# Filler products of a row of ones between the first steps of TensorE in a one-core decoder layer

## The chip, the cores and the metric

The kernel runs on one core of a Trainium2 chip. The time is the device time of one execution in microseconds (us); the figure to compare is the median of several executions. One further execution was taken with the hardware profiler, and all rows below come from it.

## The reference

One decoder layer over 256 tokens of width 1024: a mixer (windowed attention with three dilations, and a gated short convolution), cross-attention to 256 memory tokens, and a sparse expert network with 32 experts. What the change touches is the very first step, the norm of the input and its product with the first weight matrix:

```
def rms_norm(x, g):
    xf = x.astype(jnp.float32)
    y = xf * lax.rsqrt(jnp.mean(xf * xf, axis=-1, keepdims=True) + EPS)
    return (y * g.astype(jnp.float32)).astype(x.dtype)

def hybrid_mixer(u, w_in, ...):
    proj = u @ w_in
    ...

u = rms_norm(h, norm_mix[l])                      # h = x at first
h = h + hybrid_mixer(u, w_in[l], ...)
u = rms_norm(h, norm_cross[l]);  h = h + memory_cross_attention(...)
u = rms_norm(h, norm_moe[l]);    h = h + moe_ffn(...)
return rms_norm(h, norm_final)
```

## The kernel before

Each engine has its own hand-written program, and the engines meet at named semaphores. An engine works through its program strictly in order; nothing is reordered by a planner.

**The head of the program.** SyncE issues the loads: the two 128-row tiles of x (L397), the 128x128 identity `ident` (L398), then six pieces of `w_in`, 1 MB each (L400), then small vectors. ScalarE issues the load of the gain row `g_row` (L946). TensorE first spreads the gain over 128 partitions: two products of a row of ones (`ones_row`, one partition, 128 columns) with half of `g_row` (512 columns) into PSUM banks 0 and 1 (L528). ScalarE squares each tile of x and sums it (L951), VectorE and ScalarE make the reciprocal root, and VectorE writes the normed and gained tile to `normed` (L1190; in the profile this tile lies in `qk`). TensorE transposes each normed tile in eight 128x128 blocks to banks 4 and 5, or 6 and 7 (L521, in `turn_normed`).

**Splitting in two parts.** The projections work with a high and a low part of each operand in fp32r. ScalarE copies the high part of a weight piece in two halves (L958, `high`) and of the transposed x (L964, one tile of 128 tokens each); VectorE subtracts to get the low parts (L1197 and L1204). ScalarE's order is: piece 0, x tile 0, x tile 1, then piece 1.

**The projections.** A unit is 256 output columns: 48 matmuls of 128x256. The first unit (L561, `first_unit`) runs in three passes of 16: high by high, low weights by high x, high weights by low x. All later units (L550, `project_cut`) alternate the parts. ScalarE copies each result out of PSUM (L944) when its unit is done, and splits the piece for the unit after next when the unit that used its place is done.

**Behind it.** The units go on through attention and the output projections, the loads of later pieces wait for the places to come free, and so do the loads of the expert weights, which are 2 MB each (L378 to L380) and go on to the end.

**PSUM.** Bank 3 is not used by anything until the attention scores.

Of the kernel before, what the change touches and what calls it, by code (L numbers as in the profile page):

```python
# [46 lines left out]
P = 128  # L47
T, D = 256, 1024
TT = T // P
DC = D // P  # L50
# [59 lines left out]
def build(nc, io):  # L110
    ctx = ExitStack()
    with ctx:
# [3 lines left out]
        def sem(name):  # L116
            return ctx.enter_context(nc.semaphore(name))
# [10 lines left out]
        ident = const[:, C_IDENT:C_IDENT + P]  # L128
# [30 lines left out]
        normed = flat_qk[:, 0:TT * D].rearrange("p (a d) -> p a d", a=TT)  # L159
# [9 lines left out]
        g_row = gates[0:1, :, :, :].rearrange("p a c t -> p (a c t)")[:, 0:D]  # L169
        ones_row = gates[0:1, :, :, :].rearrange("p a c t -> p (a c t)")[:, D:D + P]  # L170
# [71 lines left out]
        def bank(b, lo=0, n=512):  # L242
            return ps[:, b * 512 + lo:b * 512 + lo + n]
# [35 lines left out]
        s_sq, s_var, s_std, s_nrm, s_trn, s_xT = (sem(n) for n in (  # L279
            "sumsq_ready", "var_ready", "std_ready", "normed_ready", "normed_turned", "xT_ready"))  # L280
# [65 lines left out]
        def wide_piece(piece):  # L346

            return piece.rearrange("p c n -> p (c n)").rearrange("p (c n) -> p c n", c=4)
# [162 lines left out]
        def _(pe):  # L511
# [4 lines left out]
            def turn_normed(k):  # L516

                for tt in range(TT):
                    pe.wait_ge(s_nrm, TT * k + tt + 1)
                    for c in range(DC):  # L520
                        last = nc.tensor.transpose(bank(4 + 2 * tt, c * P, P), normed[:, tt, c * P:(c + 1) * P], ident)  # L521
                    last.then_inc(s_trn, 1)
# [4 lines left out]
            for half in range(2):  # L527
                last = nc.tensor.matmul(bank(half), ones_row, g_row[:, half * 512:(half + 1) * 512], start=True, stop=True)  # L528
            last.then_inc(s_gain_spread, 1)
            pe.wait_ge(s_ident, 16)  # L530
            turn_normed(0)

            PARTS = ((0, 0), (0, 1), (1, 0))
            HIGH, LOW = PARTS[:2], PARTS[2:]
# [108 lines left out]
            for m in range(U_ATTN, U_CONV):  # L643
                pe.wait_ge(s_lo, 2 * m + 2)
                for j in range(4):
                    for c in range(4):
                        for wp, xp in PARTS:
                            last = nc.tensor.matmul(  # L648
                                bank(4 + 2 * (m - U_ATTN), j * T, T),
                                wide_piece(cut[:, m % 2, wp, :, :])[:, c, j * P:(j + 1) * P], ya_part[xp][:, c, :],  # L650
                                start=(c == 0 and wp + xp == 0), stop=(c == 3 and wp == 1))
# [37 lines left out]
            for tt in range(TT):  # L689
                for m in range(MH):  # L690
                    last = nc.tensor.matmul(bank(2 + 2 * tt, m * T, T), qcT[:, m, tt * P:(tt + 1) * P], kmT[:, m, :],
                                            start=True, stop=True)
                    if m % 2:
                        last.then_inc(s_cs, 1)
            for tt in range(TT):
                for m in range(MH):
                    if m % 2 == 0:
                        pe.wait_ge(s_cn, 2 * tt + m // 2 + 1)
                    for b in range(TT):
                        last = nc.tensor.transpose(bank((6, 2)[tt], (m * TT + b) * P, P),  # L700
                                                   pc[:, tt, m, b * P:(b + 1) * P], ident)
                last.then_inc(s_ct, 1)
            for tt in range(TT):
                pe.wait_ge(s_cpt, tt + 1)
                for m in range(MH):
                    for b in range(TT):
                        last = nc.tensor.matmul(bank(tt, m * P, P), vm[:, b, m * MHD:(m + 1) * MHD],
                                                pcT[:, tt, m, b, :], start=(b == 0), stop=(b == TT - 1))
# [862 lines left out]
```

## Time and profile before

| | us |
|---|---|
| median of 3 executions | 1317.25 |
| the 3 executions | 1315.02 to 1317.62 |
| the profiled execution | 1315.82 |
| its span in the trace | 1314.0 |
| busy in the span: TensorE matmul / VectorE / ScalarE | 1245.4 / 396.6 / 272.3 |
| DMA | 467.50 MB, mean 356 GB/s |

The span is the stretch from the first to the last recorded instruction; 1.8 us of the profiled execution lie outside it. Times in rows are counted from the span's start. A 32-bit product of TensorE appears in the records as several: one product of 512 columns in the source is two MATMUL records (two products on L528 are "x4"), and a transpose is one record. The recorded duration of a matmul covers its way through the array too, so several overlap: the pace is read from start to start, or from a stretch divided by its count.

### The profile page before, as it was taken

Reading aid. Unit: us, or ns where it says so; the run is one execution under the profiler, and the core shown is the slowest. Engines: PE = TensorE matmul, PEld = TensorE weight load, DVE = VectorE, ACT = ScalarE, POOL = GpSimd, SP = SyncE. Lnnn points to the kernel's source line nnn. Section 1 sums busy time; section 2 is a strip of 40 time slices with the busy share of each in tenths; the row PEclk is TensorE's granted clock in tenths of the full one; section 3 lists DMA queues with packets and bytes.
Section 4 is the critical chain, followed back from the end, with each engine's and each line's share of the span. In section 5 each row is a group of like instructions: output and inputs, shape, how many; then the busy total and the mean of one; then the engine's idle time right before and its main releaser. Section 6 shows DMA issues by size and latency. Waiting matters only on the chain.

```text
span 1314.0 us, 16974 instructions
## 1 busy us (share of the span) xinstructions
PE 1245.4 (95%) x7214; PEld 685.9 (52%) x7214; DVE 396.6 (30%) x623; ACT 272.3 (21%) x397; POOL 8.2 (1%) x26
## 2 busy tenths in 40 slices
PE   8999999999999999999999999999989999999986
PEld 7999999999863333333333333333333333333332
DVE  4446666676541121111211111211111111211112
ACT  4445555645430101001010000010000000100001
POOL 0000000100000000000000000000000000000000
PEclk9999999999999999999999999999999999999999
DMA  9654454476678999999999999999999999999995
GB/s 327 221 192 129 161 161 161 148 254 224 279 297 346 390 428 430 426 426 428 429 428 428 430 428 427 429 428 428 429 429 427 428 430 428 428 429 428 428 428 233
DMA packets 86994, 467.50 MB, mean 356 GB/s; under 512 B 5693, under 2 KB 59141, under 8 KB 62374
## 3 DMA queue, kind: packets, MB, share of 16 engines
q1 hardware_dynamic: 86484, 465.66, 87.0%
q0 software_dynamic: 464, 1.18, 0.3%
q8 instruction: 35, 0.57, 0.2%
q14 instruction: 9, 0.07, 0.0%
q10 hardware_dynamic: 2, 0.00, 0.0%
HBM read 465.78 MB, written 1.05 MB: 355 GB/s over the span
## 4 chain that ended last, share of the span: by engine, by line
PE 59%; DMA 35%; DVE 3%; ACT 1%; issue 1%; DVEq 0%; SPq 0%; ACTq 0%
PE ps L821 27%; PE ps L550 22%; DMA ring<-in_w_exp_up 13%; DMA ring<-in_w_exp_gate 13%; DMA slot<-in_w_exp_up 5%; DMA slot<-in_w_exp_gate 3%; PE ps L788 2%; PE ps L870 1%; PE ps L714 1%; DVE gates L1483 1%; DVE xg L1463 1%; ACT gates L1125 1%; PE ps L648 1%; PE ps L812 1%; PE ps L587 1%
## 5 line engine op out<-in xcount | busy, mean ns | idle before, releaser
L821 PE MATMUL ps<-ring,xg 128*64 128x512 f32 x1520 | 343.9, 597 | 21.9 <-DMA ring<-in_w_exp_gate 17.2
L821 PEld LDWEIGHTS ps<-ring,xg 128*64 128x64 f32 x1520 | 102.4, 136 | 232.1 <-issue 181.8
L821 PE MATMUL ps<-ring,gates 128*64 128x512 f32 x768 | 171.5, 595 | 11.0 <-ACT gates L1125 11.0
L550 PE MATMUL ps<-xT_hi,cut 128*128 128x256 f32 x992 | 178.6, 280 | 0.0
L1197 DVE TENSOR_TENSOR cut<-ring,cut 128x1024 fp32r<-128x1024 f32 x108 | 127.4, 1222 | 101.0 <-ACT cut L958 101.0
L550 PEld LDWEIGHTS ps<-xT_hi,cut 128*128 128x128 f32 x992 | 152.2, 188 | 1.2 <-issue 0.7
L550 PE MATMUL ps<-xT_lo,cut 128*128 128x256 f32 x496 | 122.8, 280 | 0.0
L1123 ACT ACTIVATE gates<-gates 128x512 f32<-128x512 f32 x32 | 20.2, 632 | 484.8 <-DVE gates L1479 484.8
L958 ACT CAST cut<-ring 128x1024 fp32r<-128x1024 f32 x108 | 107.8, 1048 | 59.3 <-PE ps L550 57.1
L821 PEld LDWEIGHTS ps<-ring,gates 128*64 128x64 f32 x768 | 53.2, 137 | 112.4 <-issue 95.7
L550 PEld LDWEIGHTS ps<-xT_lo,cut 128*128 128x128 f32 x496 | 93.3, 188 | 0.0
L1483 DVE TENSOR_SCALAR gates<-ps 128x512 f32<-128x512 f32 x32 | 22.1, 692 | 226.7 <-PE ps L821 226.7
L1125 ACT COPY gates<-ps 128x512 f32<-128x512 f32 x32 | 18.8, 586 | 343.2 <-PE ps L870 343.2
L1470 DVE COPY gates<-ps 128x512 f32<-128x512 f32 x32 | 22.1, 692 | 220.0 <-PE ps L821 220.0
L1381 DVE TENSOR_SCALAR bias_of<-const 128x128 fp32r<-128x128 f32 x33 | 9.5, 287 | 239.5 <-PE ps L821 239.5
L834 PE MATMUL ps<-gates,spreadT 64*128 64x512 f32 x264 | 65.6, 615 | 0.9 <-DVE gates L1470 0.9
L788 PEld LDWEIGHTS ps<-pick,nh_hi 128*128 128x128 f32 x256 | 49.0, 191 | 26.0 <-issue 26.0
L821 PE MATMUL ps<-slot,xg 128*64 128x512 f32 x240 | 54.5, 596 | 6.4 <-DMA slot<-in_w_exp_gate 5.0
L788 PE MATMUL ps<-pick,nh_hi 128*128 128x128 f32 x256 | 60.5, 282 | 0.0
L821 PE MATMUL ps<-qk,xg 128*64 128x512 f32 x264 | 60.3, 598 | 0.0
L788 PE MATMUL ps<-pick,nh_lo 128*128 128x128 f32 x256 | 58.8, 275 | 0.0
L788 PEld LDWEIGHTS ps<-pick,nh_lo 128*128 128x128 f32 x256 | 49.1, 192 | 0.0
(245 smaller groups left out, 1165.0 us busy)
## 6 DMA issues: line engine op xcount, KB each, us to landing
ring<-in_w_exp_up SPq DMA_DIRECT2D x49, 2048.0 KB, 35.4
ring<-in_w_exp_down SPq DMA_DIRECT2D x48, 2048.0 KB, 34.5
ring<-in_w_exp_gate SPq DMA_DIRECT2D x46, 2048.0 KB, 33.0
ring<-in_w_in SPq DMA_DIRECT2D x30, 1024.0 KB, 5.2
qk<-in_w_exp_gate SPq DMA_DIRECT2D x9, 2048.0 KB, 32.9
slot<-in_w_exp_up SPq DMA_DIRECT2D x8, 2048.0 KB, 34.3
qk<-in_w_exp_down SPq DMA_DIRECT2D x8, 2048.0 KB, 33.3
slot<-in_w_exp_down SPq DMA_DIRECT2D x8, 2048.0 KB, 35.3
```

Source lines behind the costliest of these rows:

```text
L550: last = nc.tensor.matmul(bank(b, j * T, T), s_, m_, start=(c == 0 and wp + xp == 0), stop=(c == DC - 1 and wp == 1))
L587: last = nc.tensor.matmul(bank(2 + GROUPS * u + g, at, keys), qk[rs, 0, g, i, qs], qk[rs, 1, g, i, 0:keys], start=True, stop=True)
L648: last = nc.tensor.matmul(bank(4 + 2 * (m - U_ATTN), j * T, T), wide_piece(cut[:, m % 2, wp, :, :])[:, c, j * P:(j + 1) * P], ya_part[xp][ ...
L788: last = nc.tensor.matmul(bank(6, c * 2 * SLOTS, 2 * SLOTS), part[:, tt, cs], pick[:, tt, :, :], start=(tt == 0 and part is nh_hi), stop=( ...
L821: last = nc.tensor.matmul(bank(b)[half * SLOTS:(half + 1) * SLOTS, :], w0(part, j), row(s, j)[:, half * 512:(half + 1) * 512], start=(bias ...
L834: last = nc.tensor.matmul(bank(2 * tt + half), spreadT[rs, tt, :], y_sb[rs, :], start=False, stop=False, skip_group_check=True)
L958: nc.scalar.copy(cut[:, k, 0, cs, :], src[:, cs, :]).then_inc(s_hi, 1)
L1123: nc.scalar.activation(act_s, act_g, ACT.Sigmoid, scale=ALPHA).then_inc(s_sig, 1)
L1125: nc.scalar.copy(hdnT, bank(6).rearrange("p (j s) -> p j s", j=4)).then_inc(s_hT, 1)
L1197: nc.vector.tensor_tensor(cut[:, k, 1, cs, :], src[:, cs, :], cut[:, k, 0, cs, :].bitcast(F32), ALU.subtract).then_inc(s_lo, 1)
L1470: nc.vector.tensor_copy(y_sb, bank(7)).then_inc(s_ysb, 1)
L1483: ins = nc.vector.tensor_scalar(act_l, bank(5), -LIMIT, LIMIT, ALU.max, ALU.min)
```

## The change

Behind the two products that spread the gain, TensorE gets filler products: the row of ones with the first half of the gain row, written to bank 3, where nobody reads them. Two of them stand ahead of the transposes of tile 0 (behind the wait for the identity), one between the transposes of tile 0 and of tile 1, and two behind those of tile 1, ahead of the first unit. The transposes themselves, their waits and their signals stay as they are; the loop of `turn_normed(0)` is written out to make room.

```
             for half in range(2):
                 last = nc.tensor.matmul(bank(half), ones_row, g_row[:, half * 512:(half + 1) * 512], start=True, stop=True)
             last.then_inc(s_gain_spread, 1)
+            def keep_warm(count):
+
+                for _ in range(count):
+                    nc.tensor.matmul(bank(3), ones_row, g_row[:, 0:512], start=True, stop=True, skip_group_check=True)
+
             pe.wait_ge(s_ident, 16)
-            turn_normed(0)
+            keep_warm(2)
+            for tt in range(TT):
+                pe.wait_ge(s_nrm, tt + 1)
+                for c in range(DC):
+                    last = nc.tensor.transpose(bank(4 + 2 * tt, c * P, P), normed[:, tt, c * P:(c + 1) * P], ident)
+                last.then_inc(s_trn, 1)
+                keep_warm(1 + tt)
```

TensorE's program before, from its start to the first unit (one row is a run of like instructions; `qk` is where `normed` lies, `gates` where the rows of ones and gain lie, the waits are the semaphores' names):

```order
1 L528 MATMUL ps<-gates 128x512 [waits mix_gain_loaded,ones_written]
2 L528 MATMUL ps<-gates 128x512
3 L521 MATMUL ps<-const,qk 128x128 [waits normed_ready,ident_loaded]
4 L521 MATMUL ps<-const,qk 128x128 x7
5 L521 MATMUL ps<-const,qk 128x128 [waits normed_ready]
6 L521 MATMUL ps<-const,qk 128x128 x7
7 L561 MATMUL ps<-xT_hi,cut 128x256 [waits x_hi_ready,hi_parts_ready]
```

The same place of TensorE's program after the change (the transposes are now on L540, the first unit on L572, the filler on L533):

```order
1 L528 MATMUL ps<-gates 128x512 [waits mix_gain_loaded,ones_written]
2 L528 MATMUL ps<-gates 128x512
3 L533 MATMUL ps<-gates 128x512 [waits ident_loaded]
4 L533 MATMUL ps<-gates 128x512
5 L540 MATMUL ps<-const,qk 128x128 [waits normed_ready]
6 L540 MATMUL ps<-const,qk 128x128 x7
7 L533 MATMUL ps<-gates 128x512
8 L540 MATMUL ps<-const,qk 128x128 [waits normed_ready]
9 L540 MATMUL ps<-const,qk 128x128 x7
10 L533 MATMUL ps<-gates 128x512 x2
11 L572 MATMUL ps<-xT_hi,cut 128x256 [waits x_hi_ready,hi_parts_ready]
```

Five products are added, and the identity's wait has moved from the transposes to the first filler product. No other engine's program changes.

## Rows read from the trace of the kernel before

**Rows 1.** The chain that ended last, 2 to 60 us: start, length, what.

```profile
2.12 6.93 DMA ring<-in_w_in
...
9.07 1.99 ACT cut L958 x2
11.06 0.38 ACT xT_hi L964
...
11.87 1.02 ACT xT_hi L964
12.89 0.14 issue
13.03 7.75 PE ps L561 x48
20.78 39.27 PE ps L550 x335
```

**Rows 2.** The same chain further on: one later unit.

```profile
131.14 5.62 PE ps L550 x48
```

**Rows 3.** Stretches of L561: length, PE busy (matmuls started), granted clock, DMA share, GB/s.

```profile
16.40:16.80 0.40, 0.40 (x4) 1.00 1.08 340
16.80:17.20 0.40, 0.40 (x3) 1.00 1.12 353
17.20:17.60 0.40, 0.40 (x6) 1.00 1.10 346
```

**Rows 4.** Timeline of the head: start, length, engine, line, what, idle before.

```profile
1.65 0.42 SPq L398 DMA_DIRECT2D const<-in_const  x1
2.31 3.75 PE L528 MATMUL ps<-gates 1*128 1x512 f32 x4 [2.31 <-DMA gates<-in_norm_mix]
6.24 1.28 DVE L1190 SCALAR_TENSOR_TENSOR qk<-h,small,ps 128x1024 f32<-128x1024 f32 x1
7.67 3.69 PE L521 MATMUL ps<-const,qk 128*128 128x128 f32 x16 [1.61 <-DVE qk L1190]
8.05 1.28 DVE L1190 SCALAR_TENSOR_TENSOR qk<-h,small,ps 128x1024 f32<-128x1024 f32 x1
12.42 2.35 DVE L1204 TENSOR_TENSOR xT_lo<-ps,xT_hi 128x1024 fp32r<-128x1024 f32 x2
```

**Rows 5.** Single instructions by line: ns min/median/max, first and last start.

```profile
L528 PE MATMUL ps<-gates x3: 1056/1056/1056, 3.3 to 5.0; 1*128 1x512 f32 x3
L521 PE MATMUL ps<-const,qk x16: 421/421/467, 7.7 to 10.9; 128*128 128x128 f32 x16
L521 PE MATMUL ps<-const,qk x32: 272/272/273, 276.9 to 326.8; 128*128 128x128 f32 x32
L561 PE MATMUL ps<-xT_hi,cut x32: 276/415/553, 13.0 to 18.6; 128*128 128x256 f32 x32
L700 PE MATMUL ps<-const,gates x16: 272/273/330, 355.9 to 358.7; 128*128 128x128 f32 x16
```

**Rows 6.** The DMA view of 0 to 30 us: KB, median us to landing.

```profile
const<-in_const SPq DMA_DIRECT2D x1, 64.0 KB, 4.3
```

**Rows 7.** The timeline of TensorE at later places (columns as in rows 4).

```profile
276.93 1.91 PE L521 MATMUL ps<-const,qk 128*128 128x128 f32 x16
355.91 3.06 PE L700 MATMUL ps<-const,gates 128*128 128x128 f32 x16 [1.78 <-DVE gates L1355]
...
362.38 7.03 PE L714 MATMUL ps<-ring,v 128*128 128x512 f32 x16
```

**Rows 8.** Waits of ScalarE, 20 to 120 us: us in total, times, longest.

```profile
ACT qk L944 <- PE ps L550: 34.4, 11, 3.2
ACT v L944 <- PE ps L550: 19.2, 6, 3.2
```

**Rows 9.** All engines by stretch: PE, PEld, DVE, ACT, POOL, clock, DMA share, GB/s.

```profile
330.00:340.00 10.00, 10.00 (x87) 10.00 (x86) 6.09 (x5) 6.06 (x7) 0.00 (x0) 1.00 0.11 21
350.00:360.00 10.00, 7.38 (x43) 5.90 (x44) 8.05 (x19) 7.41 (x20) 0.00 (x0) 1.00 1.01 431
390.00:400.00 10.00, 10.00 (x53) 4.28 (x54) 3.99 (x18) 0.87 (x2) 2.15 (x4) 1.00 0.24 66
```

**Rows 10.** The chain near the end.

```profile
1249.53 3.68 PE ps L821 x16
...
1253.22 35.42 DMA ring<-in_w_exp_up
...
1288.69 3.68 PE ps L821 x16
```

## The prediction

> **What bounds the kernel now.** I read the chain of waits first, since the change lies in the first 13 us and can only matter there if those are on the chain. They are [rows 1]: the first weight piece lands at 9.05, ScalarE splits it until 11.06, then makes the high part of the two x tiles until 12.89, and TensorE starts the first unit at 13.03. The transposes are not on this chain. Both tiles are turned by 11.36 (7.67 + 3.69) [rows 4], before ScalarE wants the second at 11.87. So the start at 13.03 is set by the load and by ScalarE, and no filler can pull it forward.
>
> From 13.03 on the chain is TensorE alone: 7.75 us for the 48 matmuls of the first unit, then unit after unit without a gap. A later unit of the same 48 matmuls takes 5.62 us [rows 2]. The 2.13 us between the two are the whole prize. Where they lie is seen in short stretches [rows 3]: until about 17.0 three or four matmuls of 256 columns start in 0.4 us, from 17.2 on six do. The matmuls themselves shrink from 415 to 276 ns [rows 5]. 256 columns in some 0.21 us is the 1.2 GHz level, in 0.117 us (5.62 / 48) about the 2.4 GHz level. The granted-clock column says 1.00 all through and does not show this step; pace and duration do. So the first 4.0 us of dense work (13.03 to 17.0) ran at half pace, which costs half of that, 2.0 us, in agreement with 2.13.
>
> Everything ahead ran at half pace too: a transpose took 421 ns there against 272 ns at 276.9 us [rows 5]. What TensorE did before: matmuls from 2.31 to 6.06, idle 1.61 us, transposes from 7.67 to 11.36, idle 1.67 us (11.36 to 13.03), then the unit [rows 1, 4].
>
> **The price of what is added.** Five products, each two records. Four records of this very shape start 0.86 us apart (3.3, 4.1, 5.0) [rows 5], so a filler product costs 1.72 us at half pace. At full pace the nearest row is L714, also 512 columns of 32 bits: 16 records in 7.03 us, less 0.16 us of tail, is 0.43 us each [rows 7], so 0.86 us a product. Eight transposes cost 1.76 us at half pace (0.22 us apart, from 16 in 3.69 less the tail [rows 4]) and 0.88 us at full pace (16 in 1.91 less the tail [rows 7]). No other engine gets an instruction. The gain is spread before any filler runs, so the norm on VectorE at 6.24 [rows 4] stays where it is. The identity, issued at 1.65, takes 4.3 us to land [rows 4, 6], so it is there at 5.95; the last spreading product leaves the array's entry at 5.0 + 0.86 = 5.86. Moving the identity's wait to the filler therefore costs at most 0.1 us of idle time.
>
> **The new order in time.** TensorE now has, from 5.95 on, two fillers, eight transposes, one filler, eight transposes, two fillers, and only then the first unit. At half pace throughout: 5.95 + 3.44 = 9.39; + 1.76 = 11.15; + 1.72 = 12.87; + 1.76 = 14.63; + 3.44 = 18.07. At full pace from the start: half of these 12.12 us, so the last filler ends at 12.0, or a little later if the second tile of `normed`, ready at 9.33 (8.05 + 1.28) [rows 4], is waited for. It isn't: at full pace TensorE comes to it at 5.95 + 1.72 + 0.88 + 0.86 = 9.41.
>
> In between, call W the moment at which the pace doubles. The last filler then ends at (W + 18.07) / 2. The first unit starts there or at 13.03, whichever is later. The second set of transposes ends at (W + 14.63) / 2 and ScalarE needs about 1.4 us from there to the unit's start (0.2 of tail, 1.02 for the copy, 0.14 of signal [rows 1]); that is always less than the 1.72 us which the two last fillers take even at full pace, so it never ends last. This gives three marks:
>
> - W up to 8.0: the fillers are hidden, the unit starts at 13.03 and takes 5.62. Gain 2.13 us.
> - W beyond 8.0: each us of W costs half a us. At W = 9.95 the gain is 1.15.
> - W = 12.25: (12.25 + 18.07) / 2 + 5.62 = 20.78, no change. Behind it the change loses.
>
> **Where W falls.** The trace has one rise: at 17.0, 4.0 us after dense work began at 13.03. Counted from the first product at 2.31, with nothing but the 0.1 us at the identity as a gap, this puts W at 6.3. Counted from the first filler at 5.95, because 3.56 us of the same products had not raised the pace of the transposes at 7.67 [rows 4, 5], it puts W at 9.95. Most of this span lies below 8.0, and I take the gain of 2.13; the bounds are 1.15 and 2.13 on this trace. Between the end of the fillers (12.0 to 12.2) and 13.03 TensorE is idle for under 1 us; ahead of 355.91 it was idle for 1.78 us [rows 7] and the transposes behind it had a median of 273 ns, full pace [rows 5]. So the pace should hold over that gap.
>
> The Trainium skill ("TensorE: Matmul & The Clock Gate", Part 1, Seeing it yourself and the warm-up note) says that the number of slow matmuls at a start differs from run to run, 6, 11 or 14 in one kernel; the trace, a single execution with some 19 slow ones, can't show the spread. Taken over to here it would let the gain differ from run to run. The rows give a bound for that in another way: the profiled execution took 1315.82, 1.43 below the median of 1317.25. If all of that were a shorter slow stretch, the usual one would have 1.43 more to give back, a gain of up to 2.13 + 1.43 = 3.56 in the median.
>
> **Whether the gain reaches the end.** The operands of the first unit's passes must be there at the higher pace. Low weights: ready before 12.6, wanted at 13.03 + 1.87 = 14.90. Low x: VectorE done at 12.42 + 2.35 = 14.77 [rows 4], wanted at 16.77. Both hidden, the second by 2.0 us. Later, ScalarE waits for TensorE some 3.1 us in each unit (34.4 us in 11 waits and 19.2 in 6 [rows 8]), never for a load, so a shift of 2.1 us is passed on and eats nothing but slack. The expert loads fill the memory's bandwidth only in parts of 300 to 440 us: 431 GB/s at 350 to 360, but 21 at 330 to 340 and 66 at 390 to 400 [rows 9]. In the low stretches they wait for places that TensorE frees, so the stream starts as much earlier as TensorE does. At the end, where the chain alternates between a 35.42 us load and 3.68 us of TensorE [rows 10], that stream is what ends, 2.13 us earlier. The sum for the profiled execution: 1315.82 - 2.13 = 1313.7. For the median: 1317.25 - 2.13 = **1315.1**, 0.16% less. A measurement of this kernel can tell about 0.2%, 2.6 us, from no change, so the forecast is "within 0.2%".
>
> **Rivals.**
>
> *A, the fillers don't raise the pace; slower.* They use one of 128 partitions. If what raises the pace is a well filled array, TensorE stays at half pace through all of it and the first unit can't start before 18.07, 5.04 us late, then takes 7.75 as now: 1317.25 + 5.04 = 1322.3. For it: 3.56 us of such products left the next transposes at 421 ns. Against: 3.56 us is less than the 4.0 us that the unit needed, so the row settles nothing. It decides from W = 12.25.
>
> *A', the transposes don't help, only the ones do; slower too.* Then the pace must rise within the run of ones that ends at 9.39, and if it does, this is the forecast (at most half of 9.39 - 8.0, 0.7 us, less). If it misses that, what follows is broken up by two sets of transposes of 1.76 us, it may not rise at all before the unit, and the time is A's 1322.3. For it: 3.69 us of transposes ended at 421 ns still [rows 4, 5]. Against: at 276.9 sixteen transposes in a row ran on at full pace, so they at least don't drop it within 1.8 us [rows 5, 7]. The Trainium skill has this as a rule (same page, Part 4: transposes don't count as busy TensorE time for the clock); the trace doesn't contradict it.
>
> *B, the rise comes late.* W between 10 and 12.25: the fillers give back what the unit gains, the change lies between -1.1 and 0: 1316.2 to 1317.25. For it: counting from the first filler gives 9.95 already.
>
> *C, more than the forecast.* The usual slow stretch is longer than the profiled one, gain 2.6 to 3.6: 1313.7 to 1314.6. For it stands only the 1.43 us between the profiled execution and the median, which may as well be something else.
>
> *D, the gain is made and lost again*, in the load stream: 1317.2. Against it stand the idle stretches in rows 9 and the waits in rows 8; little is left for it.
>
> **How the numbers follow.** The forecast's case (gain 1.1 to 2.6) 0.50, C 0.17, B and D together 0.10, A 0.18, A' with a miss 0.05. Faster by over 0.2% is C and a little of the forecast's edge: 0.18. Slower is A and A': 0.23. The rest is within 0.2%: 0.59. Forecast, C, B and D hold 0.77, so eight in ten need A's time: the range runs from 1313.4 (C's 1313.7 with some scatter) to 1322.6. The forecast's own range is 1314.6 to 1316.2.
>
> **What will show it.** In the changed kernel's trace: the transposes of tile 0 at 272 ns instead of 421, at the latest those of tile 1; the later fillers 0.43 us apart instead of 0.86; the first unit starting at 13.0 and lasting 5.6; the last expert rows 2.1 us earlier. Wrong would be: fillers at 1056 ns to the last and a first unit at 18; or a first unit that starts beyond 13.6, which means W beyond 9.1; or a first unit that starts with 415 ns matmuls although the fillers had reached full pace, which means that the idle time before it drops the clock again.

## The result and the profile after

The changed kernel takes 1322.35 us, median of 6 (1321.13 to 1323.62); the kernel before, run beside it, 1316.52 (6 runs, 1315.02 to 1318.09). The ratio is 1.004, 95% interval 1.003 to 1.005: slower by 5.8 us, beyond the 2.6 us that can be told from no change. The prediction was 1315.1 and "within 0.2%". The profiled execution has a span of 1320.5 us, 6.5 more than before.

The chain of waits of the changed kernel, first 60 us (start, length, what), against [rows 1]:

```profile
1.65 4.80 DMA const<-in_const
...
6.50 3.77 PE ps L533 x4
10.27 1.90 PE ps L540 x8
12.17 2.00 PE ps L533 x2
14.17 1.90 PE ps L540 x8
16.07 3.71 PE ps L533 x4
19.78 7.73 PE ps L572 x48
27.51 32.61 PE ps L561 x278
```

Before, the load and ScalarE led up to the first unit at 13.03. Now TensorE's own program leads up to it without a gap: fillers (L533) and transposes (L540) are the chain from 6.50 to 19.78, and the first unit (L572) still takes 7.73 us against 7.75 in [rows 1]. Nothing was gained there. Its end moved from 20.78 to 27.51, by 6.73.

Single instructions by line (ns min/median/max, first and last start), against [rows 5]:

```profile
L533 PE MATMUL ps<-gates x10: 1052/1056/1217, 6.5 to 18.7; 1*128 1x512 f32 x10
...
L540 PE MATMUL ps<-const,qk x16: 421/421/475, 10.2 to 15.6; 128*128 128x128 f32 x16
```

The fillers last 1056 ns to the end, the transposes 421: half pace from 2.4 to beyond 19.7, although the engine was hardly ever idle. The stretches of the first unit show where it rose (length, PE busy and, in parentheses, the matmul records that touch the stretch, then clock, DMA share, GB/s):

```profile
23.60:24.00 0.40, 0.40 (x4) 1.00 1.17 402
24.00:24.40 0.40, 0.40 (x5) 1.00 1.22 417
24.40:24.80 0.40, 0.40 (x6) 1.00 1.05 341
```

At about 24.0, 4.2 us after the unit's start at 19.78. Before, the records that touch a stretch went from three to six at 17.2 [rows 3], 4.2 us after 13.03 as well. The unit behaved as if the 17 us of work ahead of it had not been.

The loss goes through to the end. The last expert load on the chain starts at 1259.98 against 1253.22 [rows 10]:

```profile
1259.98 35.42 DMA ring<-in_w_exp_up
```

That is 6.76 us, the same as at the first unit.

### The profile page after: what moved, and what is told of

Its sections match the earlier page's. It is cut to its first block, busy times and chain, and to the rows that moved or that the text cites. A ratio compares the mean times of both kernels' runs of the same rounds, so it can differ in the third digit from the quotient of the medians.

```text
span 1320.5 us, 16993 instructions
## 1 busy us (share of the span) xinstructions
PE 1255.0 (95%) x7224; PEld 688.8 (52%) x7224; DVE 396.8 (30%) x623; ACT 272.6 (21%) x397; POOL 8.2 (1%) x26
## 4 chain that ended last, share of the span: by engine, by line
PE 60%; DMA 35%; DVE 3%; ACT 1%; issue 1%; DVEq 0%; SPq 0%
PE ps L832 27%; PE ps L561 22%; DMA ring<-in_w_exp_up 13%; DMA ring<-in_w_exp_gate 13%; DMA slot<-in_w_exp_up 5%; DMA slot<-in_w_exp_gate 3%; PE ps L799 2%; PE ps L881 1%; PE ps L725 1%; DVE gates L1494 1%; DVE xg L1474 1%; ACT gates L1136 1%; PE ps L659 1%; PE ps L533 1%; PE ps L823 1%
## 5 line engine op out<-in xcount | busy, mean ns | idle before, releaser
L832 PE MATMUL ps<-ring,xg 128*64 128x512 f32 x1520 | 343.9, 597 | 21.9 <-DMA ring<-in_w_exp_gate 17.2
L561 PE MATMUL ps<-xT_hi,cut 128*128 128x256 f32 x992 | 178.6, 280 | 0.0
L561 PEld LDWEIGHTS ps<-xT_hi,cut 128*128 128x128 f32 x992 | 152.2, 188 | 1.2 <-issue 0.7
L561 PE MATMUL ps<-xT_lo,cut 128*128 128x256 f32 x496 | 122.8, 280 | 0.0
L561 PEld LDWEIGHTS ps<-xT_lo,cut 128*128 128x128 f32 x496 | 93.3, 188 | 0.0
```

Source lines behind the costliest of these rows:

```text
L561: last = nc.tensor.matmul(bank(b, j * T, T), s_, m_, start=(c == 0 and wp + xp == 0), stop=(c == DC - 1 and wp == 1))
L832: last = nc.tensor.matmul(bank(b)[half * SLOTS:(half + 1) * SLOTS, :], w0(part, j), row(s, j)[:, half * 512:(half + 1) * 512], start=(bias ...
```

## The experiments

The theory after the result: products of one partition don't raise the pace of the array, products of 128 partitions do. Rivals: it is the 32-bit kind of the product that fails; it is the constant operand; nothing but the projection's own matmuls raises it. Every kernel below is the changed kernel with another filler or with its filler in other places (before_again is the kernel before itself), and only bank 3, which nobody reads, receives it. "Rise" is the moment at which the pace of TensorE's records doubles.

### More rows, same kind

```
-                    nc.tensor.matmul(bank(3), ones_row, g_row[:, 0:512], ...)
+                    nc.tensor.matmul(bank(3), h[:, 0, 0:P], h[:, 0, 0:512], ...)
...
+            pe.wait_ge(s_x[0], 16)
```

> The same five 32-bit filler products in the same places, but both operands come from x tile 0 and fill all 128 partitions (in the changed kernel: one partition). Theory 1, a filler must fill the array's rows to raise the pace: filler starts at 6.5 us, the pace rises some 4 us later (about 10.5), the last filler then ends near 15.2 and the first unit takes 5.6 us, so its end is near 20.8 and the time is that of before, 1316.5. Theory 2, no 32-bit product raises the pace, whatever its rows: filler records 0.86 us apart to the end, first unit at 19.8, 1322.3.

Measured (rows128_f32): 1315.67 us (10 runs), ratio to before 0.9992 (0.9982 to 1.0002). The chain of waits:

```profile
7.15 3.71 PE ps L533 x4
10.86 1.31 PE ps L541 x8
12.17 0.86 PE ps L533 x2
13.03 0.87 PE ps L541 x8
13.91 1.72 PE ps L533 x4
15.63 5.55 PE ps L573 x48
```

The first four filler records take 3.71 us, half pace. Within the first eight transposes the pace doubles: they take 1.31 us, between the 1.90 of the changed kernel and the 0.87 that follows. That puts the rise at about 11.6, 4.5 us after the filler began at 7.08. From there on everything costs half: 0.86 us where the changed kernel had 2.00, 1.72 where it had 3.71, and 5.55 for the first unit. What is saved is spent again on the filler, so this comes out even with before. Count, places and kind of product are the same; the rows differ, and with them the data (x for ones and gain). Against the kernel before, run beside each, that is 0.5 us under and 5.8 us over, so it is worth 6.3 us.

### The kind of product

bf16 filler with the same number of columns at the same pace: four products of 512 where one 32-bit product stood. GpSimd writes the operands from x tile 0; the two kernels differ in the partitions alone.

```
+            nc.gpsimd.tensor_copy(fill[:, :], h[:, 0, 0:P + 512]).then_inc(s_fill, 1)
...
-                for _ in range(count):
-                    nc.tensor.matmul(bank(3), ones_row, g_row[:, 0:512], ...)
+                for _ in range(4 * count):
+                    nc.tensor.matmul(bank(3), fill[0:R, 0:P], fill[0:R, P:P + 512], ...)   # R = 1 or 128
...
+            pe.wait_ge(s_fill, 1)
```

> Filler in bf16 instead of 32 bits, still from one partition: four products of 512 columns where one 32-bit product stood, so the same time at half pace (0.43 us each). GpSimd makes the bf16 operands from x tile 0. Theory 1 (rows count): no rise, 0.43 us apart to the last, first unit near 19.8, 1322.3. Theory 2 (the 32-bit kind is what fails): pace rises about 4 us into the filler, time near 1316.5.

Measured (row1_bf16): 1322.6 us (4 runs), ratio 1.0044 (1.0027 to 1.0061).

> As the run before in bf16 and with the same columns, but from all 128 partitions. Both theories: the pace rises about 4 us into the filler, at 10 to 11 us; then products 0.22 us apart, last filler near 15, first unit 5.6 us, time near 1316.5. If even this doesn't rise, both theories fall and something else (a fixed moment, or the transposes between) decides.

Measured (rows128_bf16): 1316.16 us (10 runs), ratio 0.9999 (0.999 to 1.0009). The filler's records, one partition first, then 128 (ns min/median/max, first and last start):

```profile
L537 PE MATMUL ps<-fill x20: 582/628/629, 7.2 to 19.3; 1*128 1x512 bf16 x20
```

```profile
L537 PE MATMUL ps<-fill x20: 379/379/634, 6.9 to 15.1; 128*128 128x512 bf16 x20
```

One partition: 628 ns from first to last. 128 partitions: 634 at first, then 379. Kind and data are the same, so the theory of the 32-bit product falls. x itself in one partition fails too, so it is not the constant row either.

### Constant operands

```
-            nc.gpsimd.tensor_copy(fill[:, :], h[:, 0, 0:P + 512]).then_inc(s_fill, 1)
+            nc.gpsimd.memset(fill[:, :], 1.0).then_inc(s_fill, 1)
```

> bf16 filler from 128 partitions as in rows128_bf16, but both operands hold the constant 1.0 instead of x. If only the rows in use matter, the rise comes at about 11 and the time is near 1316.2. If the row of ones failed because its operand never changes (one partition of varying data failed too, but with one partition), no rise: first unit near 19.8, 1322.3.

Measured (rows128_ones): 1316.0 us (10 runs), ratio 0.9998 (0.9989 to 1.0007). The chain:

```profile
6.54 3.18 PE ps L536 x8
9.71 0.87 PE ps L544 x8
...
14.05 5.54 PE ps L576 x48
```

All transposes are at full pace here, and the eight fillers took 3.18 us where eight at half pace take 3.5: the rise came within them, near 9.2, 2.6 us after the first (about 11 was expected). Constant data raise the pace as well as x does. Rows remain as the cause. How many of the 128 it takes is open: only 1 and 128 were tried.

### Do transposes count?

```
-                for _ in range(count):
-                    nc.tensor.matmul(bank(3), ones_row, g_row[:, 0:512], ...)
+                for c in range(DC * count):
+                    nc.tensor.transpose(bank(3, c % 4 * P, P), h[:, 0, c % DC * P:(c % DC + 1) * P], ident)
```

> The five filler products are replaced by five times eight transposes of x tile 0 (128 partitions, 128 columns, the same form as the real ones; 1.76 us per eight at half pace, as much as one product was). If transposes count towards the pace (theory 3a), the rise comes some 4 us after the filler's start, at 10.5 to 11, and the time is near 1316.2 as with the other 128-partition fillers. If they do not (theory 3b, A' of the prediction), 421 ns to the last transpose, first unit near 19.8, 1322.3.

Measured (fill_transposes): 1316.13 us (10 runs), ratio 0.9994 (0.9984 to 1.0003). The chain:

```profile
7.12 3.60 PE ps L533 x16
10.73 1.71 PE ps L541 x8
12.43 0.98 PE ps L533 x8
...
16.04 5.55 PE ps L573 x48
```

Nothing but the spreading products and transposes ran before the rise, at about 12.5. So transposes from 128 partitions do raise the pace. This contradicts the rule that the prediction cited for A' (the Trainium skill, "TensorE: Matmul & The Clock Gate", Part 4); the measurement decides here. The rise came 5.5 us after the filler's start, later than the 2.6 and 4.5 above; one execution of each can't tell whether that is the transposes' doing.

### What the fillers cost where they stand

```
             pe.wait_ge(s_ident, 16)
-            keep_warm(2)
...
-                keep_warm(1 + tt)
+                keep_warm(2 * tt)
```

> Only the two filler products behind the transposes of tile 1 are left (32 bits, one partition), the other three are out. If the loss is fillers at half pace in front of the first unit: transposes end at 11.2 as before, fillers take 3.8 us more, the first unit starts near 15.0 instead of 13.0, and the time is 2.0 us over before, 1318.5. If the loss came from another place (the wait for the identity, the filler between the tiles), this would be as before, 1316.5.

Measured (last_two_only): 1318.62 us (10 runs, 1317.07 to 1320.72), ratio 1.0017 (1.0007 to 1.0026). The median is 2.5 over before, 2.0 was expected, but its profile (span 1316.6) went another way:

```profile
8.57 3.69 PE ps L539 x16
12.26 2.27 PE ps L533 x4
14.52 5.89 PE ps L571 x48
```

The four filler records took 2.27 us and not 3.7: the pace doubled within them, right behind 3.69 us of transposes, and the first unit ended at 20.41, earlier than before's 20.78. Part of the loss in this execution lies elsewhere, at 355 us, behind the same 1.78 us of idle time as in [rows 7]. The timeline, and the stretch with its granted clock:

```profile
355.57 3.52 PE L710 MATMUL ps<-const,gates 128*128 128x128 f32 x16 [1.78 <-DVE gates L1365]
358.89 4.80 PE L717 MATMUL ps<-gates,vm 128*128 128x128 f32 x32
```

```profile
350.00:360.00 10.00, 7.73 (x38) 6.24 (x39) 8.39 (x19) 6.94 (x20) 0.00 (x0) 0.88 1.02 436
```

Against 3.06 us [rows 7] and 3.74 us in the profile before:

```profile
358.80 3.74 PE L707 MATMUL ps<-gates,vm 128*128 128x128 f32 x32
```

The granted clock fell in this stretch, to a mean of 0.88, and 1.5 us were lost, 340 us behind the last filler. Another 1.2 us went at 727 us, where the chain turns from TensorE to a load of `w_exp_up` that took longer than in the profile before. The chain of last_two_only, then that of before:

```profile
728.11 34.28 DMA slot<-in_w_exp_up
```

```profile
726.94 33.10 DMA slot<-in_w_exp_up
```

So this profile doesn't confirm the price of the fillers; only the median of ten speaks for it. The other half of the same question has a clean profile:

```
-                keep_warm(1 + tt)
+                keep_warm(1 - tt)
```

> The changed kernel without its last two filler products (three of one partition are left: two ahead, one between). At half pace the second tile's transposes end near 16.0; ScalarE's copy then takes 1.2 us and is on the chain again, first unit near 17.2: 4.2 us over before, 1320.3. Theory that the loss is spread evenly over the five products (1.15 each): 3.5 over before, 1319.6.

Measured (first_three_only): 1320.85 us (6 runs), ratio 1.003 (1.0018 to 1.0042).

```profile
13.90 1.91 PE ps L540 x8
...
15.84 1.02 ACT xT_hi L975
...
16.99 8.05 PE ps L572 x48
```

The first unit starts at 16.99 behind ScalarE's copy, 17.2 was expected. Its end, 25.04, is 4.3 over before's 20.78, and the median is 4.0 over. The interval of the ratio, 2.4 to 5.5 us, leaves room for the 3.5 of even shares too. It is the chain that speaks: without the two last products it ends on ScalarE's copy, as expected.

### Filler only in the gaps

If 128 rows raise the pace and fillers ahead of the transposes only cost time, the filler should be as long as the gap. Three bf16 products of 0.43 us (the filler of rows128_bf16, with `range(1 * count)` for its `range(4 * count)`) behind the spreading, none between the tiles, three behind the transposes:

```
-            keep_warm(2)
+            keep_warm(3)
...
-                keep_warm(1 + tt)
+                keep_warm((0, 3)[tt])
```

> 128-partition bf16 filler only where TensorE sat idle: three products of 0.43 us behind the spreading of the gain, none between the tiles, three behind tile 1's transposes. Nothing is pushed back. If transposes count (3a): dense from about 6 or 7 on, rise near 10.5, first unit starts at 13.0 to 13.5 and takes 5.6: 1314.1. If they do not (3b): the count begins anew behind the transposes, rise near 15.5 to 16.3 instead of 17: gain 0.4 to 0.8, 1315.5. If the filler is too short to matter: 1316.1.

Measured (gaps_rows128): 1315.11 us (11 runs) against 1316.81, ratio 0.9984 (0.9975 to 0.9993).

```profile
11.13 1.92 ACT xT_hi L980 x2
...
13.19 5.92 PE ps L577 x48
```

The first unit starts as before, behind ScalarE, and takes 5.92 us; it ends at 19.11, 1.67 earlier. That is the mechanism of 3a, and the profiled execution took 1313.89. The median, 1.7 under before, lies 1.0 above 3a's 1314.1; the next runs show one way in which the gain goes missing. They are the one-partition twin, and the same kernel measured again:

> The same short bf16 filler in the same two gaps as gaps_rows128 (three products of 0.43 us behind the spreading of the gain, three behind the transposes), but from one partition. Nothing is pushed back, so whatever is left is the filler's effect on the pace. Rows must be filled: pace as before, first unit from about 13.1 and 7.0 to 7.8 us long, time as before, 1316.5. If it were enough that TensorE is not idle: as gaps_rows128, first unit 5.6 to 5.9 us, 1315.0.

Measured (gaps_row1): 1317.15 us (11 runs) against 1316.57, ratio 1.000 (0.9991 to 1.0009).

> gaps_rows128 a second time, beside its one-partition twin on the same chip: rise near 10, first unit from about 13.1 in 5.9 us, 1.5 us below before. If the first look was luck: rise elsewhere and no difference to its twin.

Measured (gaps_rows128_b): 1315.58 us (11 runs), ratio 0.9989 (0.998 to 0.9998). The two first units, one partition, then 128:

```profile
13.84 8.43 PE ps L577 x48
```

```profile
13.77 7.23 PE ps L577 x48
```

The twin's unit is not shortened at all. The 128-row kernel gives 7.23 in this profile, not 5.9. Its stretches tell why:

```profile
10.20:10.60 0.40, 0.40 (x6) 1.00 1.06 371
...
13.40:13.80 0.40, 0.03 (x1) 0.51 1.09 343
...
14.60:15.00 0.40, 0.40 (x4) 0.50 1.13 356
...
17.00:17.40 0.40, 0.40 (x6) 1.00 1.13 356
```

Six transpose records touch the 0.4 us at 10.2, as many as at full pace in [rows 3]: the pace had risen. Then 2.38 us without work, since the first weight piece landed at 9.79 and not at 9.05, and the granted clock stood at a mean of 0.51 in the 0.4 us in which the unit began. Here the column does show the low level, 0.50, which is 1.2 GHz.

> 128-partition bf16 filler of constant ones, written by GpSimd at 1 us, so that two products stand ahead of the spreading of the gain too (from about 1.3 us), then three behind it without a wait for the identity, three behind the transposes. If the early ones add to the count, the rise comes before 10, maybe within the fillers at 6 to 7.5, and the transposes run at 272 ns; the first unit then takes 5.6 and the time is 1314.5 to 1315.0. If the 3.75 us of one-partition spreading in between let the count begin anew, rise near 10 as in gaps_rows128, same time as that. If the early filler holds up the gain: the spreading ends later than 6.2 and the time is over gaps_rows128.

```
+            pe.wait_ge(s_fill, 1)
+            keep_warm(2)
             pe.wait_ge(s_ones, 1)
             pe.wait_ge(s_gmix, 16)
...
+            keep_warm(3)
             pe.wait_ge(s_ident, 16)
```

Measured (gaps_early_ones): 1315.26 us (11 runs), ratio 0.9989 (0.9979 to 0.9998).

```profile
14.10 5.78 PE ps L577 x48
```

The rise came near 10 again, no earlier. The two products ahead of the gain (1.60 to 2.56) bought nothing, and the spreading products of one partition, 3.75 us long, lay in between. The unit started at 14.10, after 2.62 us of idle time, and took 5.78: this time the pace had held.

> The kernel before, looked at once more: does the rise always come 4.0 us after 13.03, and does the gain row always land at 2.3 us? In the runs so far the gain landed between 2.3 and 3.4 us; if the gain lands late, the transposes end at 12.2 and the first unit starts near 13.4. If 3.7 us of transposes can raise the pace on their own in some executions (as the rise in last_two_only suggests), the first unit may take less than 7.75 us.

Measured (before_again): 1316.59 us, span 1314.8. The chain, and stretches around the first unit:

```profile
12.31 1.93 ACT xT_hi L964 x2
...
14.38 7.39 PE ps L561 x48
```

```profile
14.60:15.00 0.40, 0.40 (x4) 0.59 1.13 358
...
17.80:18.20 0.40, 0.40 (x4) 0.65 1.12 353
18.20:18.60 0.40, 0.40 (x6) 1.00 1.09 343
```

Two things. The first piece landed at 10.39, so the first unit started at 14.38 and not 13.03, and its end is 21.77. And the granted clock fell at 14.6, so it had been up: the last transposes, at 11.1, are down to 347 ns from 421. The transposes of the kernel before can raise the pace by themselves, and it was lost again behind 2.9 us of idle time, 0.3 us into the unit.

### Longer filler in the second gap

Open was whether that idle time costs the rest of the 2.13 us.

```
+            keep_warm(3)
             pe.wait_ge(s_ident, 16)
-            keep_warm(2)
...
-                keep_warm(1 + tt)
+                keep_warm((0, 8)[tt])      # 5 in the second kernel
```

> 128-partition bf16 filler of ones: three products behind the spreading, eight behind the transposes. At the high pace the eight take 1.73 us (11.4 to 13.1), so the idle time ahead of the first unit is 0 to 1.3 us instead of 1.7 to 2.9. If the idle time is what makes the pace fall in some executions: 1314.4 to 1314.8, the first unit at full pace. If the pace has not risen by 11.4, the eight take up to 3.4 us, to 14.8, and the unit starts up to 1.0 us late but at full pace. If idle time doesn't matter: as gaps_rows128, 1315.3.

> As gaps_3_8_rows128 with five products behind the transposes: 1.1 us at the high pace, 2.15 at the low one (13.6 at the latest). Idle ahead of the first unit 0.5 to 1.8 us. Expected between the two others: 1314.8; less risk of a late start, more of a fall.

> The eleven products of gaps_3_8_rows128 from one partition. If only the rows count: pace low in the filler (eight products 3.5 us, to 14.9), first unit starts at 14.9 instead of 13.0 to 14.4 and takes 7 to 8 us: 1.0 to 1.9 us over before, 1317.8. If being busy behind the transposes is enough: like its twin, 1314.6.

Measured: eight products of 128 rows (gaps_3_8_rows128) 1315.13 us (12 runs), ratio 0.9989 (0.998 to 0.9997); five (gaps_3_5_rows128) 1315.84 (11 runs), 0.9993 (0.9984 to 1.0001); eight of one row (gaps_3_8_row1) 1317.34 (11 runs), 1.0005 (0.9997 to 1.0014). The first units of the three in this order:

```profile
13.69 5.93 PE ps L576 x48
```

```profile
13.30 5.93 PE ps L576 x48
```

```profile
14.82 8.42 PE ps L576 x48
```

Idle ahead of the two 128-row units were 0.41 and 0.51 us, and both started at full pace. The one-row twin kept its filler at half pace to 14.75 and gained nothing by being busy. But the times of the four 128-row gap kernels (1315.1 to 1315.8) overlap, and so do their ratios: that less idle time is worth anything in the median is not shown, and the 1314.8 that was expected of the five was missed by 1.0. The profile with eight also lost clock at 350 to 360 us (0.83) and had a slow load at 727 us, as last_two_only did; its unit ended 1.2 us earlier than before's, its span is 1.0 longer (1315.0).

The profile with five shows the longest way to a rise. TensorE behind its first three filler products (5.99 to 7.45):

```profile
7.75 3.69 PE L544 MATMUL ps<-const,qk 128*128 128x128 f32 x16 [0.30 <-DVE qk L1205]
11.23 1.56 PE L536 MATMUL ps<-fill 128*128 128x512 bf16 x5
```

All sixteen transposes ran at half pace (3.69 us, as in [rows 4]), the pace rose at about 11.9 within the five products, 5.9 us after the first filler.

## Why the prediction was wrong

**What bounds the kernel: right.** The first unit's slow stretch was the prize, about 2 us. rows128_f32 and rows128_ones took 5.55 us for the unit, 5.62 was assumed.

**Where W falls: wrong, the step that failed.** "The trace has one rise: at 17.0, 4.0 us after dense work began at 13.03. Counted from the first product at 2.31 ... this puts W at 6.3", and the filler at 5.95 gave 9.95. Both counts took any product for dense work. For a filler of 128 rows the count is roughly right (a rise 2.6 to 5.9 us after its start), but for one of one row W never came: ten records at 1056 ns. The row that spoke against it, 3.56 us of such products with the next transposes still at 421 ns, was set aside because "3.56 us is less than the 4.0 us that the unit needed, so the row settles nothing". But that the row was short did not make it speak for the forecast, and nothing else spoke of one-partition products. In the runs the unit started at 19.78, still at half pace, and took 7.73 us. Also, "most of this span lies below 8.0" does not hold by its own numbers: of 6.3 to 9.95, 1.7 us lie below and 1.95 above.

**The price of the fillers: right in kind, too small.** At half pace throughout the first unit was to start at 18.07; it started at 19.78. The terms: the first filler, held by the identity, started at 6.50, not 5.95 (0.55); the two first products took 3.77 instead of 3.44 with the change to transposes behind them (0.33); twice eight transposes 1.90 instead of 1.76 (0.28); the middle product 2.00 instead of 1.72 (0.28); the last two 3.71 instead of 3.44 (0.27). Together 1.71. That moving the identity's wait "costs at most 0.1 us of idle time" was wrong by itself: in the trace TensorE waits 0.38 us for it.

**A reading that was wrong.** The counts in parentheses in [rows 3], read as matmuls started, are records that touch a stretch: at half pace starts are 0.21 us apart, so two start in 0.4 us, and four records are seen because each lasts 415 ns. The two paces of the prediction, 0.21 and 0.117 us, don't hang on it; the rise was nearer 17.2 than 17.0.

**Rival A: its mechanism is what happened.** Its 1322.3 and the measured 1322.35 agree more closely than its working deserves; that is luck. The median moved by 5.8 and not by 5.04, and it moved from 1316.52, not from the 1317.25 of three executions: the two misses, 0.8 and 0.7, cancel. In the profiles the unit's end moved by 6.73. Of the 0.9 between that and the median's 5.8, 0.7 is that the profiled execution of the kernel before (1315.82) was faster than its median. How much later its first unit usually ends isn't known; in before_again it was 21.77, and 27.51 - 21.77 = 5.7.

**A': the rule behind it doesn't hold here.** fill_transposes shows that transposes raise the pace. What part the three separate runs of transposes and one-row fillers had in the changed kernel isn't settled: before_again shows a rise at the end of 3.6 us of uninterrupted transposes and last_two_only one shortly behind them, gaps_row1 and gaps_3_8_row1 none with the same order of work (their units took 8.43 and 8.42 us), and the changed kernel splits the transposes by 2.00 us of one row. Whether the splitting took away a rise that might have come was not tried alone.

**The gap ahead of the unit: half wrong.** "The pace should hold over that gap" was taken from one place in one execution. The same place (1.78 us idle at 355) lost it in last_two_only, and 2.38 us lost it in gaps_rows128_b while 2.62 kept it in gaps_early_ones. The length of the gap alone doesn't decide.

**Whether a shift reaches the end: right for this change.** 6.73 us at the first unit, 6.76 at the last load. But the load at 727 us took 33.10 us in the profile before and 34.28 in that of last_two_only, and such a difference is passed on too: it is of the size of the gain that was sought.

**C and D: not met.** The changed kernel made no gain that could be larger or be lost. Even where the pace was raised without pushing anything back, the gain was 0.8 to 1.7 us, below the 2.13, and on the edge of what can be told.

## What to carry to other kernels

Work meant to keep TensorE's pace up has to use the array's rows: a product of one partition costs as much time as one of 128 (3.71 us for four records, either way) and did nothing for the pace in five kernels. Size it by the gap at the low pace, because that is the pace at which it will run if it fails, and put it where TensorE waits for something else; ahead of work on the chain, five useless products cost 5.8 us. And before relying on a filler, look for the transition in the trace, starts that come twice as close and shorter records (421 to 272 ns), and not for a busy engine.

## What the runs showed of the hardware

- The pace rose with 128-partition work of every kind tried (32-bit, bf16, constant, transposes), 2.6 to 5.9 us after the filler behind the spreading began. In the nine profiles with such filler it had risen by 12.5 us. In the six with one-partition filler it rose within the first unit in five (19.5 to 24.3 us), and in last_two_only at about 12.9, shortly behind the transposes. It did not rise in 13.3 us (6.50 to 19.78) of one-partition products parted by two runs of transposes of 1.9 us.
- In all seventeen profiles the granted-clock column says 1.00 over the first 8 us, while records run at half pace; it shows 0.50 only after a fall. At a program's start, pace and record durations tell, and the column doesn't.
- The pace can be lost at a gap of 1.78 us in the middle of the kernel in some executions (350 to 360 us, clock 0.83, 0.88 and 0.91 in three of the seventeen profiles), which cost 1.5 us in last_two_only. The first weight piece landed between 9.05 and 10.39 us, and the load at 727 us took 33.10 to 34.53 us where it was on the chain. All three differ from execution to execution; that they make up the 5 us by which executions of one kernel differ is not shown.
